# Attention scores as 64-row matmuls into two banks, and the feed-forward's x buffers in the places of attention's

**Trace summary.** The page is one execution under the profiler, slowest core; times in us unless marked ns, Lnnn a source line. Parts: engine busy times, 40 slices in busy tenths (PEclk is TensorE's granted clock), DMA queues, the critical chain, the costliest instruction groups (busy, mean ns, idle before and its releaser), DMA issues.

```text
span 1901.7 us, 32688 instructions; the slowest of 8 cores (1888.5 to 1901.7 us)
## 1 busy us (share of the span) xinstructions
PE 1725.6 (91%) x11658; PEld 904.0 (48%) x11658; DVE 958.5 (50%) x1705; ACT 795.8 (42%) x1356; POOL 70.2 (4%) x82
## 2 busy tenths in 40 slices
PE   5787788888988888897589999999999999999998
PEld 2444455555555555554344444444444444444443
DVE  1377788868867777776533233332323323333222
ACT  2366778867768877877622010110101101011010
POOL 2100000000000000001110000000000000000000
PEclk8998999999999999999889999999999999999999
DMA  9854433323224311119984211203011030210201
GB/s 292 277 149 101 107 106 113 115 69 115 70 66 108 93 70 54 53 47 172 173 152 93 100 34 55 79 1 122 12 67 67 1 122 12 78 56 12 78 1 67
DMA packets 61469, 169.00 MB, mean 89 GB/s; under 512 B 5504, under 2 KB 22528, under 8 KB 60288
## 3 DMA queue, kind: packets, MB, share of 16 engines
q1 hardware_dynamic: 42752, 144.04, 22.3%
q0 software_dynamic: 18560, 22.87, 8.4%
HBM read 156.21 MB, written 33.55 MB: 100 GB/s over the span
## 4 chain that ended last, share of the span: by engine, by line
PE 64%; ACT 11%; issue 10%; DVE 9%; DMA 4%; SPq 1%; ACTq 0%; DVEq 0%
PE p_po L928 16%; PE p_pss L910 16%; PE p_pss L905 16%; ACT t_P L1132 5%; PE p_fb L742 4%; PE p_fb L707 4%; DMA t_stage<-w_mod 2%; PE p_po L853 2%; PE p_pss L833 2%; DVE t_P L1243 1%; PE p_pss L829 1%; PE p_pss L663 1%; DMA t_xin<-xs_scratch 1%; DVE t_xnT L1171 1%; ACT t_junk L1023 1%
## 5 line engine op out<-in xcount | busy, mean ns | idle before, releaser
L1147 ACT ACTIVATE t_sg<-p_pss 128x512 f32<-128x512 f32 x176 | 105.1, 597 | 783.0 <-PE p_pss L905 765.8
L1132 ACT ACTIVATE t_P<-p_pss 128x1024 bf16<-128x1024 f32 x378 | 380.4, 1017 | 113.8 <-PE p_pss L829 57.3
L910 PE MATMUL p_pss<-t_xn2T,t_wu 128*128 128x512 bf16 x1408 | 334.3, 380 | 6.0 <-DVE t_actT L1495 6.0
L905 PE MATMUL p_pss<-t_xn2T,t_wg 128*128 128x512 bf16 x1408 | 333.1, 379 | 0.0
L1495 DVE TENSOR_TENSOR t_actT<-p_pss,t_sg 128x512 bf16<-128x512 f32 x176 | 121.7, 692 | 410.3 <-PE p_pss L910 403.8
L928 PE MATMUL p_po<-t_wd,t_actT 128*128 128x512 bf16 x1408 | 305.2, 379 | 0.0
L707 PE MATMUL p_fb<-t_w_in_bf,t_xnT 128*128 128x512 bf16 (+1 forms) x1168 | 265.0, 361 | 2.5 <-ACT t_raw L991 1.3
L910 PEld LDWEIGHTS p_pss<-t_xn2T,t_wu 128*128 128x128 bf16 x1408 | 138.0, 98 | 173.3 <-issue 8.1
L928 PEld LDWEIGHTS p_po<-t_wd,t_actT 128*128 128x128 bf16 x1408 | 137.8, 98 | 166.1
L905 PEld LDWEIGHTS p_pss<-t_xn2T,t_wg 128*128 128x128 bf16 x1408 | 136.7, 98 | 159.4 <-issue 0.5
L1506 DVE TENSOR_TENSOR t_tmp<-p_po,t_g_bc 128x512 f32<-128x512 f32 x64 | 44.3, 692 | 212.5 <-PE p_po L928 212.5
(11 more groups left out here) (150 smaller groups left out, 1622.9 us busy)
## 6 DMA issues: line engine op xcount, KB each, us to landing
t_stage<-w_mod SPq DMA_DIRECT2D x24, 1024.0 KB, 10.2
t_xt<-x SPq DMA_DIRECT2D x32, 512.0 KB, 4.9
t_xres<-x SPq DMA_DIRECT2D x32, 512.0 KB, 3.6
xs_scratch<-t_xres SPq DMA_DIRECT2D x32, 512.0 KB, 2.7
t_xin<-xs_scratch SPq DMA_DIRECT2D x32, 512.0 KB, 4.5
t_xrs<-xs_scratch SPq DMA_DIRECT2D x32, 512.0 KB, 3.4
out<-t_xrs SPq DMA_DIRECT2D x32, 512.0 KB, 2.6
t_wf<-w_in SPq DMA_DIRECT2D x8, 1152.0 KB, 20.9
```

What stands on the lines that cost most here:

```text
L905: mm = e.matmul(pg[J % 2], wg[g][:, k, jj * 128:(jj + 1) * 128], xn2T[blk % 2][:, k, :], start=(k == 0), stop=(k == 7))
L910: mm = e.matmul(pu[J % 2], wu[g][:, k, jj * 128:(jj + 1) * 128], xn2T[blk % 2][:, k, :], start=(k == 0), stop=(k == 7))
L1132: e.activation(P[:, G % RP, :], pss[G % 2][:], AF.Exp).then_inc(s_P, 1)
L1147: e.activation(sg[:], pg[J % 2], AF.Silu).then_inc(s_sg, 1)
```

**Starting point.**

| what | value |
|---|---|
| median of 3 runs | 1905.81 us |
| the profiled execution: its time, its span | 1903.3 us, 1901.7 us |
| TensorE busy, weight loads apart | 1725.6 us (91%) |
| VectorE busy | 958.5 us (50%) |
| ScalarE busy | 795.8 us (42%) |
| exponentials of score groups (ScalarE) | 378, 380.4 us |
| attention's first and last score matmul | 148.3 us, 956.7 us |

**Computes.**

```python
h = _modulate(_rms_norm(x, norm1_g[l]), sh1, sc1)
q_a, k_a, v_a, q_b, k_b, v_b = _in_proj(h, w_in[l])
...
s_loc = jnp.einsum('bnqkgd,bnjkd->bnkgqj', qb, kb) * scale          # A, masked to |i-j| <= 128
s_ctx = jnp.einsum('bnqkgd,bjkd->bnkgqj', qb, k_ctx) * scale
...
s_loc = jnp.einsum('bnhqd,bnjhd->bnhqj', qb, kg) * scale + bias     # B, masked to the neighbourhood
s_ctx = jnp.einsum('bnhqd,bjhd->bnhqj', qb, k_ctx) * scale
p = jax.nn.softmax(jnp.concatenate([s_loc, s_ctx], axis=-1), axis=-1)
...
x_new = x + g1 * _merge(o_a, o_b, on_a[l], on_b[l], w_out[l])
h2 = _modulate(_rms_norm(x_new, norm2_g[l]), sh2, sc2)
x_new = x_new + g2 * _swiglu(h2, w_gate[l], w_up[l], w_down[l])
```

**Modification.** Scores are computed by matmuls over 64 rows, rows 0 to 63 for one half of the heads and rows 64 to 127 for the other, and the two halves write different banks of `pss`. `qT` holds the queries without zeros, in one copy per tile, and the memset of `qd` is gone. For B the order of heads in `pss`, `P` and the bias changes (`HEADS_B`). At the handover the two `xin` buffers of the feed-forward lie where `xt` was, `load_xin` waits for the last norms of attention's x in place of the last projection, and tiles 0 to 3 are loaded from iteration `NX - 2` on and normalised one in each iteration from `NX` on.

```diff
+HEADS_B = [0, 2, 4, 6, 1, 3, 5, 7]
...
-            g = np.where(vis[None], rpb[:, dr, dc], np.float32(NEG))
+            g = np.where(vis[None], rpb[HEADS_B][:, dr, dc], np.float32(NEG))
...
-NORM2 = {NX + 1: (0,), NX + 2: (1, 2), NX + 3: (3,)}
+NORM2 = {NX + t: (t,) for t in range(4)}
...
-    qd = sb("keys", "qd", [128, RQ, 8, 2, 128], BF16)
+    qT = sb("keys", "qT", [128, RQ, 8, 128], BF16)
...
-    xn2T = [sb("xpath", "xn2T0", [128, 8, 512], BF16), sb("merge", "xn2T1", [128, 8, 512], BF16)]
     xin = [sb("xpath", "xin%d" % i, [128, D]) for i in range(2)]
     xn2 = sb("xpath", "xn2", [128, D], BF16)
+    xn2T = [sb("xpath", "xn2T0", [128, 8, 512], BF16), sb("merge", "xn2T1", [128, 8, 512], BF16)]
...
             def load_xin(t):
-                sp.wait_ge(s_C, c_count(NX - 1, 4))
+                sp.wait_ge(s_xn, min(NX, NX - 1 + t))
+                sp.wait_ge(s_xsq, min(NX, NX - 1 + t))
                 sp.wait_ge(s_xn2, t - 1)
...
-                if NX <= it < NX + 3:
-                    load_xin(it - NX)
-                if it == NX + 2:
-                    load_xin(3)
+                if NX - 2 <= it < NX + 2:
+                    load_xin(it - NX + 2)
...
-            e.memset(qd[:], 0.0).then_inc(s_qz, 1)
...
             def scores(G):
...
-                q = qd[:, n % RQ]
+                q = qT[:, n % RQ]
                 if kind == "A":
...
                     for g in range(2):
-                        mm = e.matmul(dst[:, g * 512:(g + 1) * 512].rearrange("p (j i) -> p j i", j=4), k, q[:, 0:4, g, :], start=True, stop=True)
+                        rows = slice(64 * g, 64 * g + 64)
+                        mm = e.matmul(dst[:, g * 512:(g + 1) * 512].rearrange("p (j i) -> p j i", j=4), k[rows], q[rows, 0:4, :], start=True, stop=True)
                 else:
...
                     for pr in range(4):
-                        mm = e.matmul(dst[:, pr * 256:(pr + 1) * 256], k[:, pr, :], q[:, 4 + pr].rearrange("p g i -> p (g i)"), start=True, stop=True)
+                        for g in range(2):
+                            rows = slice(64 * g, 64 * g + 64)
+                            mm = e.matmul(dst[:, g * 512 + pr * 128:g * 512 + (pr + 1) * 128], k[rows, pr, :], q[rows, 4 + pr, :], start=True, stop=True)
...
             def values(G):
...
-                    mm = e.matmul(po[:, c0:c0 + 65], P[:, G % RP, h * 128:(h + 1) * 128], v[:, hv, 0:65],
+                    at = h if kind == "A" else HEADS_B.index(h)
+                    mm = e.matmul(po[:, c0:c0 + 65], P[:, G % RP, at * 128:(at + 1) * 128], v[:, hv, 0:65],
...
-                if it == NX - 1:
+                if it == NX - 4:
                     roots3(0, 4)
...
             def take_queries(x):
...
-                for g in range(2):
-                    tc = e.tensor_copy(qd[64 * g:64 * g + 64, i % RQ, :, g, :], bf(src)[64 * g:64 * g + 64, :].rearrange("p (j t) -> p j t", j=8))
-                tc.then_inc(s_eQX, 1)
+                e.tensor_copy(qT[:, i % RQ].rearrange("p j t -> p (j t)"), bf(src)).then_inc(s_eQX, 1)
...
             def take_xn2T(t):
...
                 elif blk == 1:
                     dve.wait_ge(s_OP, 2 * NT)
+                else:
+                    dve.wait_ge(s_C, c_count(NX - 1, 4))
```

More of the change, by code:

```diff
@@ L196, in _bank_turns @@
             uses += [("columns",)]
-        if it > NX:
+        if it >= NX:
             uses += [("xn2T", NORM2[it][0])]
@@ L222, in _bank_turns @@
             uses += [("xnT", (it + 1) // 2, 0)]
-        if it > NX:
-            uses += [("xn2T", t) for t in NORM2[it][1:]]
         if 0 <= m < NT:
@@ L415, in build @@
         s_xn2, s_xn2T, s_hid, s_y1, s_y = sem("s_xn2"), sem("s_xn2T"), sem("s_hid"), sem("s_y1"), sem("s_y")
-        s_vone, s_qz, s_rg = sem("s_vone"), sem("s_qz"), sem("s_rg")
+        s_vone, s_rg = sem("s_vone"), sem("s_rg")
         NB = NT // 4
@@ L573, in pool_program @@
             e.memset(vaug[:], 1.0).then_inc(s_vone, 1)
-            pool.wait_ge(s_cast[1], 1)
-            pool.wait_ge(s_cast[2], 1)
-            e.memset(qd[:], 0.0).then_inc(s_qz, 1)
             def load_bias(v):
@@ L806, in between @@
                     yield
-                if it == NX + 2:
-                    xn2_transposes(NORM2[it][1])
                 if 0 <= m < NT:
@@ L820, in scores @@
                 pe.wait_ge(s_P, G - 1)
-                pe.wait_ge(s_qz, 1)
                 pe.wait_ge(s_g1, 1)
@@ L1213, in take_queries @@
                 dve.wait_ge(s_QX, i + 1)
-                dve.wait_ge(s_qz, 1)
+                dve.wait_ge(s_cast[1], 1)
                 if i >= RQ:
                     dve.wait_ge(s_S, G0[i - RQ + 1])
-                for g in range(2):
-                    tc = e.tensor_copy(qd[64 * g:64 * g + 64, i % RQ, :, g, :], bf(src)[64 * g:64 * g + 64, :].rearrange("p (j t) -> p j t", j=8))
-                tc.then_inc(s_eQX, 1)
+                e.tensor_copy(qT[:, i % RQ].rearrange("p j t -> p (j t)"), bf(src)).then_inc(s_eQX, 1)
             def take_keys(x):
@@ L1342, in x2_norm @@
                 dve.wait_ge(s_tr2, t)
+                dve.wait_ge(s_T, NX)
                 e.tensor_scalar(xn2[:], xin[t % 2][:], rs3[:, t:t + 1], None, ALU.mult).then_inc(s_xn2, 1)
@@ L1388, in between @@
                     rope(x)
-                if it > NX:
+                if it >= NX:
                     take_xn2T(NORM2[it][0])
-                if it == NX + 2:
-                    x2_norm(NORM2[it][1])
                 yield
@@ L1410, in between @@
                     take_xnT((it + 1) // 2, 0)
-                if it == NX + 2:
-                    take_xn2T(NORM2[it][1])
                 if x < NX:
```

**Outcome.** Run time stayed within half a per cent, down by 0.4%.

The kernel takes 1895.18 us, the median of 5 runs (1893.82 to 1896.86), against 1900.66, 1905.81 and 1906.06 us for the kernel before, measured beside it; runs in which the cores of one die ran slower than the others are left out of all comparisons. The ratio is 0.996, 95% interval 0.9949 to 0.9971: a real gain of about 8 us (6 to 10; the medians alone lie 11 us apart). The forecast was 1861 us, 45 us faster; the time lies inside the range given, but the gain is about a fifth of the forecast.

The account below looks back on a forecast made before the run. The prediction took attention to be bound by TensorE, with ScalarE close behind. It summed 35 us from the scores and 10 us from the handover to 45 us, 1905.8 - 45 = 1861 us, range 1826 to 1908.

Parts of the forecast that it names:

- attention is bound by TensorE: Attention, 600 to 940 us: TensorE is the bound, busy 286.71 of 340 us, with ScalarE close behind at 262.17.
- the two halves of a score group stream at the same time: Score groups: 64-row halves run concurrently, so each of 378 groups takes 0.22 us and TensorE loses 83 us of work.
- 35 us of that reach the end: Score groups: of the 83 us taken from TensorE, less than half, 35 us, was expected as gain.
- No cost for changing the rows: Score groups: the 83 us saving was summed with no price for entering or leaving a 64-row group.
- its rival: Score groups: array runs empty before and after each 64-row group, 0.16 us twice in 378 groups, 121 us, about 1934 us; 12%.
- ScalarE had 23% left: Attention, 600 to 940 us: ScalarE has only 23% left, and its evictions then end more of the waits.
- The term for the handover: Handover to the feed-forward: loading x for tiles 0 to 3 two iterations earlier removes the first wait, 10 us.
- tile 4's wait would stay: Handover: the second wait, 6.0 us on TensorE, belongs to tile 4, whose load keeps its place, and stays.

**Why the prediction was wrong.**

The prediction said: attention is bound by TensorE; the two halves of a score group stream at the same time, which takes 83 us from TensorE; 35 us of that reach the end; the earlier x loads take away a wait of 10 us; together 45 us, 1861 us. The kernel took 1895.2 us, 0.996 of before.

**The main cause.** The change leaves TensorE with nearly as much to do as before. Two 64-row halves save 0.21 us in each of 378 score groups (1,024 columns of scores each), and changing between 128 and 64 rows takes 0.10 us on the way in and 0.10 us on the way out. From the start of a projection piece of four matmuls, through the score group behind it, to the start of the next group, TensorE needs 1.28 us in place of 1.29. Its busy time fell by 6 us of 1725.6. With the score part alone the kernel ran at 0.9984 (0.9973 to 0.9996) of before, about 3 us faster.

**The halves do run side by side: right.** With both halves put on rows 0 to 63 a group held the next one back by 0.53 us in place of 0.32, and the kernel took 1924.9 us. The Trainium skill, "TensorE: Matmul & The Clock Gate", Part 3, has this concurrency, and the trace agrees (0.32 against 0.53 us).

**No cost for changing the rows: the first step that failed.** The prediction named it as its rival, at 0.16 us each way, and gave it 12%. The mechanism was there, at 0.10 us: the kernel before with one 64-row matmul of 2 columns in front of each score group was 20 us slower than one with a 128-row matmul in that place (1926.8 against 1906.6 us). The price of 0.16 us, the tail of a matmul group in the trace, was too high by half. The Trainium skill, "TensorEngine Tiling (Array Packing)", Key Properties, says "Mode switching requires drain"; the trace agrees that each change of rows costs TensorE time, 0.08 to 0.11 us, but not that the whole tail is waited for. This cost belonged in the sum, in every group, and not beside it as a rare case.

**"Attention is bound by TensorE": the second step that failed.** From 600 to 940 us TensorE was busy 286.71 of 340 us, and this was read as a bound and its groups as following each other without a gap, though 53 us of it are idle. With half of the score columns left out over all 128 rows, so that TensorE really saved 80 us with no change of rows, the kernel was only 9 us faster (0.9951, 0.9929 to 0.9972). So even a change of rows at no cost would most likely not have brought 35 us. Work added counts for more than work taken: about 70 us of TensorE's time put in by the 64-row matmuls of 2 columns cost 20 us, and some 80 us put in with both halves on rows 0 to 63 cost about 30 us. An iteration of 24 to 25 us has a half in which VectorE works nearly without a break (13.59 of 14 us) and one in which ScalarE does (13.29 of 14 us), while each is busy only 75 and 80% of 600 to 850 us. Taking half of the exponential's columns from ScalarE (143 us of its busy time) gave 40 us, taking half of the masks' columns from VectorE (59 us) about 19 us. The remark in the prediction that ScalarE had 23% left took an average over both halves for room in each. The Trainium skill, "TensorEngine Tiling (Array Packing)", PSUM Bottleneck, warns that tiling speeds up TensorE but not the evacuation of PSUM; the runs agree in so far as the exponential, which empties the score banks, gave far more than TensorE's columns, 40 against 9 us.

**The term for the handover: right in kind, half in size.** The late x load of tile 2 held TensorE up for 10.6 us, and that wait is gone. Alone, the earlier loads gave 5 us (0.9974, 0.9963 to 0.9985). One more iteration of attention now norms and transposes a feed-forward tile, where TensorE waits 1.5 and 2.4 us for VectorE, and ScalarE waits 4.0 us for a bias load (5.0 in the kernel after) that the long wait had hidden. The prediction took 10 us of wait removed for 10 us gained. That tile 4's wait would stay was right: TensorE waits 4.2 us for it, where it waited 6.0.

**What stays open.** What the 0.10 us at a change of rows consist of is not shown. Where the rows change, the weight load no longer starts under the matmul in front but 0.31 us after its start, together with its own matmul, in place of 0.21 us ahead of it; 0.10 us is the length of one load, and a wait for part of the tail of the matmul in front would fit as well. No run tells the two apart. Where the 3 us of the score part come from is open too. The query copy went from two instructions of 0.69 us on VectorE to one, about 22 us in 32 tiles, and VectorE's work passes through at about a third (19 of 59 us), which would give 7 us; the granted clock, 0.969 in place of 0.979 with the score part alone, works against it. Neither was tried by itself.

**What to carry to other kernels.**

Going to 64-row matmuls pays by what streams between two changes of rows: at about 0.2 us for in and out together, a group of 1,024 columns only breaks even. By that sum several groups in a row over 64 rows would be needed for a gain, which no run here tried. Before time is taken from the engine with the highest busy share, cut one iteration into halves or thirds with the windows view: an engine at 75% over the stage can be at 97% in one part. Then leave out half of each engine's work in turn, in kernels made for this alone, as the windows name candidates and only such runs weigh them. And when a late load is moved forward, count what the old wait had hidden, both the work of an extra iteration and the loads that are next to be waited for.

**What the runs showed of the hardware.**

A change between 128-row and 64-row matmuls costs TensorE 0.08 to 0.11 us each way, even when the 64-row matmul has only 2 columns. Between 128-row matmuls a weight load starts 0.002 us after the matmul in front of it; at a change to 64 rows it starts 0.307 us after it (medians of some 1,500 places on the eight cores, before and after, behind a matmul of 512 columns). Matmuls over the same 64 rows don't overlap (0.53 us for two of 512 columns to the next group), over different ones they do (0.32 us).

The granted clock fell at the end of attention where TensorE's work became thinner (before: busy 223.01 of 250 us at 1.00, then 39.68 and 29.27 of 50 us at 0.97 and 0.82). Mean over the span it was 0.978 to 0.982 on the cores before and 0.970 to 0.973 after. Windows of the profiled core, before, after, and with half of the score columns:

```profile
850.00:900.00 50.00, 39.68 (x439) 25.36 (x437) 33.35 (x64) 39.66 (x66) 4.44 (x5) 0.97 0.83 145
900.00:950.00 50.00, 29.27 (x316) 18.50 (x314) 25.86 (x62) 32.71 (x49) 7.64 (x11) 0.82 0.95 178
```

```profile
850.00:900.00 50.00, 37.75 (x471) 22.25 (x469) 33.22 (x71) 36.04 (x55) 4.45 (x5) 0.85 0.91 165
900.00:950.00 50.00, 35.29 (x399) 20.64 (x395) 24.64 (x54) 36.70 (x54) 7.51 (x11) 0.71 0.83 153
```

```profile
850.00:900.00 50.00, 36.13 (x424) 24.62 (x427) 33.81 (x66) 38.73 (x61) 6.06 (x8) 0.86 0.93 172
900.00:950.00 50.00, 26.90 (x301) 17.67 (x300) 25.61 (x60) 33.34 (x47) 6.00 (x8) 0.73 0.84 155
```

The clock has two levels, 1.2 and 2.4 GHz, and 0.71 is a mean of both. In this stretch the pieces of the input projection are gone, and the kernels whose score matmuls use half of the rows or half of the columns stood at the lower level for longer. It doesn't go by the length of a score group: with both halves on rows 0 to 63, where a group holds the next one back by 0.53 us, the mean was 0.963 to 0.970, and with the handover alone 0.976 to 0.983. At the lower level four matmuls of 512 columns took 1.90 us in place of 1.02. How much of the gain the clock took back was not isolated. At the handover it was little: the last five iterations took 113.8 us before and 114.9 us with the score part alone, and 113.0 us with half of the columns.
